# Eight-core encoder layer: sums of squares taken per token, the convolution's last taps and layer norm inside the attention turns, attention part of the out-projection first

**Profile.** How to read it: one execution, slowest core, us unless ns; L and a number is a source line. 1 busy time by engine, 2 the same in 40 slices (tenths; PEclk the granted TensorE clock), 3 DMA queues, 4 the chain that set the end, 5 groups by cost and what they waited for, 6 DMA issues and landing times.

```text
span 460.4 us, 7185 instructions; the slowest of 8 cores (452.2 to 460.4 us)
## 1 busy us (share of the span) xinstructions
PE 400.7 (87%) x2869; PEld 373.6 (81%) x2869; DVE 284.9 (62%) x547; ACT 214.8 (47%) x350; POOL 89.5 (19%) x48
## 2 busy tenths in 40 slices
PE   5999899950379989898998899999999999999970
PEld 4989677750378878857797899999999999999960
DVE  1899996999978877625159544444444444454442
ACT  4785311500365766634237555555555555454420
POOL 1000000000000000000006244444444444444411
PEclk9899979995598999999998899999999999999995
DMA  8963461230042433291064456566666656666506
GB/s 216 314 225 127 127 72 47 53 132 0 0 103 87 133 103 112 70 253 43 0 187 139 133 184 182 180 184 184 184 186 184 184 184 189 193 197 209 175 0 93
DMA packets 19704, 64.08 MB, mean 139 GB/s; under 512 B 3092, under 2 KB 4756, under 8 KB 19416
## 3 DMA queue, kind: packets, MB, share of 16 engines
q1 hardware_dynamic: 19400, 63.36, 48.2%
q10 hardware_dynamic: 272, 0.27, 0.4%
HBM read 61.42 MB, written 2.45 MB: 139 GB/s over the span
## 4 chain that ended last, share of the span: by engine, by line
PE 62%; DVE 20%; ACT 7%; issue 5%; DMA 4%; DVEq 0%; SPq 0%; ACTq 0%
DVE y L1007 9%; PE s_psum L439 8%; PE s_psum L440 8%; PE s_psum L444 8%; PE a_psum L444 4%; PE a_psum L440 4%; PE a_psum L439 4%; PE o_psum L582 4%; DMA w_raw<-w_units 4%; PE r_psum L444 3%; ACT w_hi L716 2%; DVE w_lo L949 2%; PE r_psum L439 2%; PE r_psum L440 2%; PE s_psum L566 2%
## 5 line engine op out<-in xcount | busy, mean ns | idle before, releaser
L409 POOL TENSOR_TENSOR w_lo<-w_raw,w_hi 128x1024 fp32r<-128x1024 f32 x35 | 85.7, 2447 | 350.6 <-ACT w_hi L716 350.6
L716 ACT ACTIVATE w_hi<-w_raw 128x1024 fp32r<-128x1024 f32 x96 | 101.4, 1058 | 62.1 <-DMA w_raw<-w_units 60.9
L949 DVE TENSOR_TENSOR w_lo<-w_raw,w_hi 128x1024 fp32r<-128x1024 f32 x61 | 76.5, 1257 | 37.1 <-ACT w_hi L716 37.1
L1007 DVE SCALAR_TENSOR_TENSOR y<-u,cst,y 128x290 f32<-128x290 f32 x120 | 54.8, 515 | 1.1
L439 PE MATMUL s_psum<-f_hi,w_hi 128*128 128x260 f32 x168 | 41.0, 282 | 0.0
L440 PE MATMUL s_psum<-f_lo,w_hi 128*128 128x260 f32 x168 | 41.0, 282 | 0.0
L439 PEld LDWEIGHTS s_psum<-f_hi,w_hi 128*128 128x128 f32 x168 | 31.6, 188 | 0.0
L440 PEld LDWEIGHTS s_psum<-f_lo,w_hi 128*128 128x128 f32 x168 | 31.6, 188 | 0.0
L439 PE MATMUL a_psum<-f_hi,w_hi 128*128 128x260 f32 x96 | 23.9, 286 | 0.0
L444 PE MATMUL s_psum<-f_hi,w_lo 128*128 128x260 f32 x168 | 23.5, 282 | 0.0
L582 PE MATMUL o_psum<-pT,v 128*64 128x256 f32 (+1 forms) x96 | 20.2, 362 | 3.8 <-DVE oa_lo L1130 3.0
(11 more groups left out here) (280 smaller groups left out, 1068.2 us busy)
## 6 DMA issues: line engine op xcount, KB each, us to landing
w_raw<-w_units SPq DMA_DIRECT2D x96, 512.0 KB, 4.4
comb<-band_bias SPq DMA_DIRECT2D x8, 640.0 KB, 5.4
xh<-x_h SPq DMA_DIRECT2D x4, 482.0 KB, 13.8
xu<-x_u SPq DMA_DIRECT2D x4, 318.0 KB, 6.9
ckT<-cache_kT SPq DMA_DIRECT2D x1, 1024.0 KB, 7.3
cv<-cache_v SPq DMA_DIRECT2D x1, 1024.0 KB, 11.0
y_out<-xu SPq DMA_DIRECT2D x3, 260.0 KB
k_out<-kT SPq DMA_DIRECT2D x4, 130.0 KB, 3.0
```

The source lines that it names most:

```text
L409: pool.tensor_tensor(w_lo[:, n % SLOTS, :], w_raw[:, n % SLOTS, :], w_hi[:, n % SLOTS, :].bitcast(F32), ALU.subtract).then_inc(lo_done["po ...
L716: act.activation(w_hi[:, n % SLOTS, :], w_raw[:, n % SLOTS, :], ACT.Copy).then_inc(hi_done, 1)
L949: dve.tensor_tensor(w_lo[:, n % SLOTS, :], w_raw[:, n % SLOTS, :], w_hi[:, n % SLOTS, :].bitcast(F32), ALU.subtract).then_inc(lo_done["dve ...
L1007: dve.scalar_tensor_tensor(out=y[:, c, :], in0=u[:, c, t:t + YW], scalar=w, in1=y[:, c, :], op0=ALU.mult, op1=ALU.add).then_inc(tap_done, 1)
```

**Timings so far.**

| what | value |
|---|---|
| device time, median of 3 runs | 462.19 us (461.22 to 464.17) |
| the profiled execution's own time | 462.17 us |
| its span on the slowest core | 460.4 us (all cores 452.2 to 460.4) |
| busy: PE, DVE, ACT, POOL | 400.7, 284.9, 214.8, 89.5 us |
| mean granted clock of TensorE, slowest core | 0.933 |

**Computes.**

```python
def trunk_layer(x, kv_past, conv_past, g_mix, w_in, rel_table, w_dw, b_dw, ln_g, ln_b,
                w_out, g_ffn, w_gate, w_up, w_down):
    z = rmsnorm(x, g_mix) @ w_in                      # D 1024 -> 2560
    q, k, v, u = jnp.split(z, [512, 1024, 1536], axis=-1)
    ...
    # 8 heads x 64, band: own chunk of 64 and the 8 before it; sample tokens: cache of 512
    o_attn = band_attention_prompt(q, k, v, rel_table)
    ...
    # a * sigmoid(g), causal depthwise convolution of 31 taps, layer norm over 512, silu
    o_conv, new_conv = conformer_conv(u, conv_past, w_dw, b_dw, ln_g, ln_b)
    x = x + jnp.concatenate([o_attn, o_conv], axis=-1) @ w_out
    h = rmsnorm(x, g_ffn)
    x = x + (jax.nn.silu(h @ w_gate) * (h @ w_up)) @ w_down   # 2816 wide
    return x, new_k, new_v, new_conv
# then a last rmsnorm
```

**Patch.** The first norm's sums of squares come from a second copy of the tokens, laid out with tokens on partitions (x_t, three DMA transfers, 3.3 MB of float32 in all): ScalarE squares a tile of 128 tokens and accumulates each row in one instruction, the roots and reciprocals are taken of single columns, and TensorE spreads them over the partitions by multiplying a broadcast column with the identity. The additions and the 318- and 482-wide reciprocals on VectorE go. Of the convolution's 124 taps, 104 stay where they were; 8 are placed between the first run evacuations and 12 in turns 0 to 5. The layer norm's sum comes in turn 8, its mean in turn 11, its variance in turn 15, and the scaling, swish (now one Silu instead of a Tanh form) and split follow the turns. The out-projection takes the attention part first: input tiles 0 to 2 of five units, then tile 3, then their convolution halves; the work for the sample tokens' values moves to turns 14 and 15. Buffers are laid over others for the new tiles.

```diff
 V_TAPS = [(c, t) for t in range(TAPS) for c in range(FT - 1)] + [(FT - 1, t) for t in range(TAPS)]
 DVE_TAPS = len(V_TAPS)
-TAPS_U, TAPS_ROOT = 11, 36
-FILL = {11: 0, 13: 1, 14: 2}
-FILL_X = {15: (0, 1), 16: (2,)}
+TAPS_U, TAPS_ROOT, TAPS_RUN = 11, 36, 104
+RUN_TAPS, TURN_TAPS = 2, 2
+LN_SUM, LN_MEAN, LN_VAR = 8, 11, 15
+SAMPLE_PV = {14: (0, 1), 15: (2, 3)}
...
             for i in range(1, 4):
                 sp.dma_start(xu[:, 2 * i:2 * i + 2, :], x_u[:, 2 * i:2 * i + 2, :]).then_inc(xu_in[i], 16)
             loads(1, 3)
+            sp.dma_start(xt_own[:, :, :], x_t[:, 3:6, :]).then_inc(xt_in[0], 16)
+            sp.dma_start(xt_s[0:DEC, :], x_t[0:DEC, 6, :]).then_inc(xt_in[1], 16)
             sp.dma_start(xh[:, 0:2, :], x_h[:, 0:2, :]).then_inc(xh_in[0], 16)
             load(3)
             sp.dma_start(xh[:, 2:4, :], x_h[:, 2:4, :]).then_inc(xh_in[1], 16)
             load(4)
             for i in range(2, 4):
                 sp.dma_start(xh[:, 2 * i:2 * i + 2, :], x_h[:, 2 * i:2 * i + 2, :]).then_inc(xh_in[i], 16)
-            loads(SLOTS, W_QK + 1)
+            loads(SLOTS, W_V + 2)
+            sp.dma_start(xt_halo[:, :, :], x_t[:, 0:3, :]).then_inc(xt_in[2], 16)
+            loads(W_V + 2, W_QK + 1)
             load_bias(0)
...
+            def spread_roots(t0, t1):
+                for t in range(t0, t1):
+                    n = P if t < VT - 1 else DEC
+                    last = pe.matmul(bank(7)[:, (t - t0) * P:(t - t0) * P + n], rcol[0:n, t:t + 1].to_broadcast([n, P]),
+                                     ident[0:n, 0:n], start=True, stop=True)
+                return last
...
                 if j == 7:
-                    pe.wait_ge(roots, 1)
+                    pe.wait_ge(rstd_ready, 1)
                 project(W_U + j, bank(j)[:, 0:NU], lambda k: a_hi[:, k, C_U:NT], lambda k: a_lo[:, k, C_U:NT],
                         range(KD), ready=split_ready if j == 0 else None).then_inc(unit_done, 1)
-                if j == 1:
-                    pe.wait_ge(sq_added, KD)
-                    pe.matmul(bank(7)[:, 0:NU], ones_d[:, :], sqsum[:, C_U:NT], start=True, stop=True).then_inc(sums_u, 1)
+                if j == 2:
+                    pe.wait_ge(rcol_ready, 1)
+                    spread_roots(3, VT).then_inc(spread, 1)
...
-                if s == 0:
+                if s == 2:
                     pe.wait_ge(a_scaled, FT)
-                    pe.wait_ge(sq_added, 2 * KD)
-                    pe.matmul(bank(7)[:, 0:C_U], ones_d[:, :], sqsum[:, 0:C_U], start=True, stop=True)
-                    for t in range(VT):
-                        n = P if t < VT - 1 else DEC
-                        last = pe.matmul(bank(7)[0:n, R0 + 2 * t:R0 + 2 * t + 2], sqsum[:, t * P:t * P + n],
-                                         ones_d[:, 0:2], start=True, stop=True)
-                    last.then_inc(sums_h, 1)
+                    pe.wait_ge(rcol_ready, 2)
+                    spread_roots(0, 3).then_inc(spread, 1)
...
                 if r == 0:
-                    pe.wait_ge(roots, 3)
...
                 n, e = divmod(h, 2)
                 pe.wait_ge(t_copied, TURN_OF[2 * h + 1] + 1)
-                if h == 0:
-                    pe.wait_ge(ln_root, 1)
...
-            def out_half(j, conv):
+            def out_part(j, k0, k1):
+                conv = k0 >= FT
...
+                if k0 == 0:
+                    pe.wait_ge(ox_lo, 1)
                     b = BANKS[j]
                     if b in RUN_BANKS:
                         pe.wait_ge(run_evac, RUNS)
+                        if b == 7:
+                            pe.wait_ge(ln_centred, FT)
+                        elif b == 4:
+                            pe.wait_ge(ln_root, 1)
                     elif b < 4:
                         pe.wait_ge(t_copied, NTURN - (NTURN - 1 - b // 2) % 2)
                     else:
                         pe.wait_ge(out_lo, FT)
-                        pe.wait_ge(ox_lo, 1)
-                else:
-                    pe.wait_ge(ox_lo, 1)
                 hi, lo = (oc_hi, oc_lo) if conv else (oa_hi, oa_lo)
                 last = project(W_OUT + j, bank(BANKS[j])[:, 0:W], lambda k: hi[:, k % FT, 0:W],
-                               lambda k: lo[:, k % FT, 0:W], range(FT, KD) if conv else range(FT),
-                               start=conv, stop=not conv, ready=ready)
-                if not conv:
+                               lambda k: lo[:, k % FT, 0:W], range(k0, k1), start=k0 == 0, stop=k1 == KD, ready=ready)
+                if k1 == KD:
                     last.then_inc(unit_done, 1)
             for r in range(AHEAD):
                 run(r)
-                if r == 2:
-                    pe.wait_ge(v_ready, VT)
-                    pe.wait_ge(ln_sum, 1)
-                    column_mean(o_psum[:, 0:YW], ones_c, ssum[:, 0:YW]).then_inc(ln_mean, 1)
             score(0)
-            pe.wait_ge(ln_added, FT - 1)
-            column_mean(o_psum[:, 0:YW], ones_c, ssum[:, 0:YW]).then_inc(ln_var, 1)
             for t in range(NTURN):
                 if t + AHEAD < RUNS:
                     run(t + AHEAD)
-                if t in FILL:
-                    out_half(FILL[t], True)
+                if t == LN_MEAN:
+                    pe.wait_ge(run_evac, RUNS - 2)
+                    pe.wait_ge(ln_sum, 1)
+                    column_mean(bank(7)[:, 0:YW], ones_c, ssum[:, 0:YW]).then_inc(ln_mean, 1)
+                for n in SAMPLE_PV.get(t, ()):
                     weigh_sample(n)
                 if t + 1 < NTURN and t + 1 != SAMPLE_TURN:
                     score(t + 1)
-                if t == NTURN - 1:
-                    out_half(3, True)
+                if t == LN_VAR:
+                    pe.wait_ge(run_evac, RUNS - 1)
+                    pe.wait_ge(ln_added, FT - 1)
+                    column_mean(bank(4)[:, 0:YW], ones_c, ssum[:, 0:YW]).then_inc(ln_var, 1)
                 if t and pv_head(t - 1) is not None:
                     weigh(pv_head(t - 1))
                 turn(t)
                 if t + 1 == SAMPLE_TURN:
                     score_sample(FT // 2, FT)
-            weigh_sample(FT - 1)
+            out_part(0, 0, FT - 1)
+            out_part(2, 0, FT - 1)
             weigh(H - 1)
-            out_half(4, True)
-            for j in range(KD):
-                if j >= EARLY_OUT:
-                    out_half(j, True)
-                out_half(j, False)
+            out_part(3, 0, FT - 1)
+            out_part(4, 0, FT - 1)
+            for j in range(EARLY_OUT):
+                out_part(j, FT - 1, FT)
+            for j in range(EARLY_OUT):
+                out_part(j, FT, KD)
+            for j in range(EARLY_OUT, KD):
+                out_part(j, 0, FT)
+                out_part(j, FT, KD)
...
-            def square(k, halo):
-                src, m = (xh, C_U) if halo else (xu, NU)
-                n = KD * halo + k
-                if n >= 2:
-                    act.wait_ge(sq_added, n - 1)
-                act.activation(sqx[:, n % 2, 0:m], src[:, k, :], ACT.Square).then_inc(squared, 1)
+            def token_squares(t):
+                m = P if t < VT - 1 else DEC
+                src = xt_halo[:, t, :] if t < 3 else xt_own[:, t - 3, :] if t < 6 else xt_s[0:DEC, :]
+                act.wait_ge(xt_in[2 if t < 3 else 0 if t < 6 else 1], 16)
+                act.activation(src, src, ACT.Square, accum_out=sumsq[0:m, t:t + 1]).then_inc(squared, 1)
+            def root(t0, t1, m):
+                act.activation(rcol[0:m, t0:t1], sumsq[0:m, t0:t1], ACT.Sqrt, scale=1.0 / D,
+                               bias=RMS_EPS).then_inc(rooted, 1)
...
-            for k in range(KD):
-                square(k, 0)
-                if k == 1:
+                if k == 3:
                     highs(1, 2)
             highs(2, 3)
-            act.wait_ge(sums_u, 1)
-            act.activation(rstd[:, C_U:NT], bank(7)[:, 0:NU], ACT.Sqrt, bias=RMS_EPS).then_inc(roots, 1)
+            for t in range(3, VT):
+                token_squares(t)
+            act.wait_ge(squared, 4)
+            root(3, 6, P)
+            root(6, 7, DEC)
...
-                square(k, 1)
                 if k in (0, 2):
                     highs(3 + k // 2, 4 + k // 2)
+            act.wait_ge(spread, 1)
+            act.activation(rstd[:, 3 * P:NT], bank(7)[:, 0:NT - 3 * P], ACT.Copy).then_inc(rstd_ready, 1)
...
-            highs(10, W_QK)
+            highs(10, 11)
             gate(3)
-            act.wait_ge(sums_h, 1)
-            act.activation(rstd[:, 0:C_U], bank(7)[:, 0:C_U], ACT.Sqrt, bias=RMS_EPS).then_inc(roots, 1)
-            act.activation(rcol[0:DEC, 2 * VT - 2:2 * VT], bank(7)[0:DEC, R0 + 2 * VT - 2:R0 + 2 * VT],
-                           ACT.Sqrt, bias=RMS_EPS)
-            act.activation(rcol[:, 0:2 * VT - 2], bank(7)[:, R0:R0 + 2 * VT - 2], ACT.Sqrt,
-                           bias=RMS_EPS).then_inc(roots, 1)
-            highs(W_QK, W_QK + 3)
-            act.wait_ge(rcol_ready, 1)
```

(215 more changed lines are left out.)

3 lines of the change are left out of this document (removed).

**Effect.** Slower: a run takes 1.5% more time than it did.

| | before | after |
|---|---|---|
| device time, median | 462.28 us | 469.14 us (468.14 to 470.87, 4 runs) |
| ratio | | 1.0151 (95% interval 1.0123 to 1.0178) |
| profiled execution, slowest span | 460.4 us | 468.8 us |

The kernel became 1.5% slower, 6.9 us; 7 us less had been predicted.

The account below looks back on a forecast made before the run. VectorE was taken to set the pace first, with TensorE nearly always busy in the turns. Terms: -11 (first score), -1 (squares), +3 (convolution halves), +2 (sample wait, layer norm tail) = -7 us: 455.2 us, range 449 to 461.

Parts of the forecast that it names:

- 12 counted: Ahead of the attention turns: first score some 11 us earlier, plus 1 us for the squares' additions and long reciprocals leaving VectorE.
- I take 3 of these 5.8 us as lost: Last turns: four convolution halves, some 1.45 us each, move behind them; they partly filled gaps, so 3 us lost.
- the wait for the sample outputs: First attention part of the out-projection: it now waits for the sample outputs, about 1.5 us.
- The squares per token: VectorE's front: additions (4.4 us) and reciprocals (2.14, 3.10 us) go, mostly lengthening a weight wait; 1 us gained.
- the token rows: DMA, already full: extra 1.7 MB, near 5.5 us, but ahead of tiles used later; nothing lost in the likeliest case.
- the taps: VectorE's stretch before the first scores: twenty serial taps leave, 11.1 us; eight return between first evacuations, 4.4 us.
- the layer norm's leaving: Before the first scores on VectorE: channel-sum additions (1.4 us) and centring and adding (about 2.8 us) go.
- the tail: Behind the turns: reciprocal, swish and splits fit mostly under five attention parts and the last head; 0.5 us added.

**Why the prediction was wrong.**

The forecast was 455.2 us and the time is 469.1 us. Most of the gain that it saw is real (9.2 us at turn 13, 12 counted); two losses in the last attention turns that it priced at 3 us and at nothing are larger than the gain, and the new squares cost 3 us where 1 us of gain was counted.

**Main cause: the last turns lost their filling.** The convolution's layer norm now ends after the attention turns, so the four convolution halves of the out-projection that TensorE computed in turns 11, 13, 14 and 16, 5.8 us of work, must come behind them. The prediction took 3 us of this as lost, since TensorE's busy shares in those turns were 8 to 9 tenths. Put behind the turns in the kernel before, with nothing else changed, these halves alone made it 12 us slower (473.3 against 461.4 us; ratio 1.0258, 1.0200 to 1.0316). With useless products of about the same length in their places it was 1.0101 times the kernel before (467.5 against 462.1 us). So about 5 us is the work that now stands in line, and 4 us (by the profiles) to 7 us (by the ratios) the clock: from 210 to 228 us TensorE was granted 0.91 on one core before and 0.72 without the filling. In the changed kernel itself the filling was not put back, but with the second loss below removed it still takes 34.5 us from turn 13's transposes to the first weight request, against 22.6 us before the change: 11.9 us, the same size, the wait for the sample outputs (1.4 us) included. The step that failed is "I take 3 of these 5.8 us as lost". It read a busy share as if only the work's own length could be lost. In these turns the softmax sets the pace: without the halves TensorE waited 5.1 us for it in the last turns instead of 1.5 us. So taking work out does not shorten them; it leaves idle time, and the clock falls.

**A term that was missing: the sample tokens' value products came a turn too early.** The change moves them to turns 14 and 15. The first one waits 4.63 us for the low part of the third head pair, until 206.88 us. Turn 14's softmax is ready then too (206.5 us), but its transposes stand in TensorE's queue behind two sample products and the scores of turn 15 and start only at 212.9 us. The granted clock was 0.50 all the while, 207 to 221 us, and the four products took 2.4 us each instead of 1.3. One turn later, in the otherwise unchanged new kernel, the time fell from 469.1 to 461.8 us, some 7 us, as much as the whole loss. The change's text named this move and the prediction gave it no price. It takes both the order and the low clock to make the loss. With useless products in the wait and the order unchanged, the kernel took 465.2 us; on the six cores whose clock was full again before the sample products, turns 13 to 16 took 19.2 us, as with the products one turn later, and on the two others at half clock 24.5 and 24.9 us.

The Trainium skill, page "TensorE: Matmul & The Clock Gate", section "What's actually happening", says that "the default state is throttled, and activity releases the throttle", with 1.2 and 2.4 GHz as the two states. The fall agrees with it: on core 1 TensorE was busy 0.39 of the 2 us from 200 to 202 us, and the granted clock fell from 1.00 to 0.50 near 202.2 us. So it was down when the wait of 4.63 us began (on core 2 alone it fell inside the wait, near 204.7 us), and in the kernel with the sample products one turn later it fell too. The rise is less simple here, and the measurement decides: from 207 to 221 us the records show TensorE busy for 14.00 of 14 us and the granted clock at 0.50 all the way.

**The squares per token cost some 3 us; 1 us of gain was forecast.** The prediction was right that VectorE's removed work would turn into waiting for weights, and wrong that this was the end of it. Those waits grew from 3.5 us to 13.5 us when only the squares were changed, and the kernel took 464.6 us against 461.4 (ratio 1.0064, 1.0040 to 1.0088). Two likely causes show in the changed kernel's trace of ScalarE (start, duration, idle before):
```profile
47.60 1.06 ACT L727 ACTIVATE w_hi<-w_raw 128x1024 fp32r<-128x1024 f32 x1 [4.02 <-DMA w_raw<-w_units]
52.24 0.47 ACT L769 ACTIVATE tmp<-tmp 128x318 f32<-128x318 f32 x1 [3.58 <-DVE tmp L979]
52.62 1.04 ACT L745 ACTIVATE xt_halo<-xt_halo 128x1024 f32<-128x1024 f32 x1
...
55.74 1.04 ACT L727 ACTIVATE w_hi<-w_raw 128x1024 fp32r<-128x1024 f32 x1
```
A weight lands late (4.02 us), with the halo rows' 1.5 MB requested ahead of it, and the next weight's high part stands behind three squares of 1024 columns; VectorE, which needs it, waits 4.61 us. That these two places make up the 3 us was not tried. The prediction took the token rows as costing nothing: it counted the 1.7 MB of own and sample rows and left out the halo rows.

**Right: the taps.** Twenty serial taps at 0.555 us, 11.1 us, were forecast to leave the stretch that TensorE waits for, and eight of them, 4.4 us, to come back before the first scores. Put back alone, the twenty delayed the first evacuation by 10.6 us, the first transposes by 7.5 us and the whole kernel by 8.0 us (477.1 against 469.1 us). Some 5 us more were gained between the first evacuation and the first transposes: with the taps put back, the first evacuation came 4.2 us later than before the change, as the stretch of taps did, and the first transposes 0.8 us earlier. That this is the layer norm's leaving was not tried alone; the forecast counted 4.2 us for it (1.4 us of additions, 2.8 us of centring and adding).

**Right: the tail.** The wait for the sample outputs was forecast at 1.5 us and is 1.44 us on the slowest core. The layer norm, swish and splits lie under the attention parts: the first convolution half starts at 240.80 us without a wait.

The terms together: taps -8, layer norm out of the first stretch about -5, squares +3, filling +12, sample products +7. This makes about +9; measured are +6.9. They were measured in different surroundings (the filling in the kernel before, within 3 us), so they need not add up exactly.

**What to carry to other kernels.**

Work that stands as filling in turns paced by another engine is worth more than its own length: without it the turns stay as long, the clock may fall, and the work comes back in line behind them. Before moving it, read the granted clock and the releasers in those turns, not the busy share alone, and test with useless work of the same length. When a product is moved ahead in an in-order queue, check what it waits for, since everything behind it waits as well. And work that is taken off an engine that waits for another one's output is gained only when the order on that other engine lets its output come earlier.

**What had not been expected of the hardware.**

TensorE kept the half clock for 14 us of unbroken work (207 to 221 us, busy 14.00 us, granted 0.50) while it computed the sample tokens' value products, scores, transposes and a column sum. The clock rose near 222.6 us, while a head's value products ran. From 221 to 229 us it was granted 0.90, though busy only 4.62 of 8 us (core 1):
```profile
202.00:207.00 5.00, 0.37 (x6) 0.28 (x4) 3.96 (x9) 2.41 (x8) 0.00 (x0) 0.52 0.00 0
207.00:221.00 14.00, 14.00 (x56) 12.72 (x56) 3.37 (x9) 1.96 (x4) 0.00 (x0) 0.50 0.00 1
221.00:229.00 8.00, 4.62 (x23) 2.89 (x22) 0.72 (x2) 4.07 (x8) 0.00 (x0) 0.90 0.00 0
```
And cores that run the same program differ in it: with the same useless products in the wait, the clock of cores 0, 2, 3, 5, 6 and 7 had fallen and come back by about 204 us (granted 0.98 to 1.00 from 204 to 208 us), and that of cores 1 and 4, full until then, fell near 204.7 us (0.58 and 0.60 in that window) and stayed at 0.50 to 218 us.
